# Moving the shared expert's second up product from the blocks stage into the routing stage of a mixture-of-experts kernel

## The chip, the cores and the metric

The kernel runs on one core of one Trainium2 chip. The metric is device time in microseconds (us), lower is better. One kernel launch computes everything, in float32. The text calls TensorE PE, VectorE DVE, ScalarE ACT, GpSimd POOL and SyncE SP, as the profile does.

## What is computed

The reference is a two-layer network over 256 latent and 256 context tokens of 1024 features. Each layer has a sequence mixer, a layer norm, a mixture of experts, and another layer norm. Only the mixture of experts matters here:

```python
def moe_ffn(t, router_w, router_bias, w1, w3, w2, sw1, sw3, sw2):
    scores = jax.nn.sigmoid(tf @ router_w.astype(F32))
    _, idx = lax.top_k(scores + router_bias.astype(F32), TOP_K)
    ...
    def expert_block(acc, blk):
        tok, g, e = blk
        xb = t_ext[tok]
        hb = jax.nn.silu(xb @ w1[e]) * (xb @ w3[e])
        return acc.at[tok].add((hb @ w2[e]) * g[:, None]), None
    ...
    shared = (jax.nn.silu(tf @ sw1) * (tf @ sw3)) @ sw2
    return acc[:n_tok] + shared
```

There are 64 experts with a hidden width of 256, of which each token uses 8, and one shared expert that sees every token. Layer 0 treats 512 tokens, layer 1 only the 256 latent ones.

## The kernel before

The function `moe` runs three stages for a layer, each a block of programs for the engines with a barrier between one stage and the next: nothing of a stage starts before all engines have ended the stage before.

**The routing stage** (`routing_stage`, from line 1437) turns the scores into lists. DVE picks the eight experts of each token and counts; PE adds up the ranks (lines 1566 and 1569). DVE then makes, for each tile n of 128 tokens (four tiles in layer 0, two in layer 1), a table of slots and a table of blocks; POOL marks the slots; PE multiplies the two tables, the "index products" (line 1580, 8 matmuls for a tile, f32). ACT copies the sum (line 1593), PE spreads it over the partitions (line 1585, 3 matmuls, semaphore `laid`), and DVE turns it into the lists of gather and scatter rows (lines 1547 to 1551) and then makes the gates (lines 1554 to 1557) and `sh_hidden[0]` (line 1559). PE has one more piece in the stage: between the ranks and the index products it runs `shared_up` with m = 0, which is half of the shared expert's hidden columns: 8 matmuls of 128x512 (layer 1: 128x256) for a = 0 (the w1 part) and 8 for a = 1 (the w3 part), 16 in all. A float32 matmul is two records in the profile, so these are 32 records.

**The blocks stage** (`blocks_stage`, from line 1606) runs blocks of 64 token slots, each for one expert. For a block, POOL issues two indirect gathers (line 1668), DVE transposes the gathered rows (line 1817, `blk_xT`), PE multiplies by w1 and w3 (`up_project`, line 1741), ACT and DVE make the hidden vector, PE transposes it (line 1734) and multiplies by w2 (`down_project`, line 1752), DVE copies, and POOL scatters. PE runs `up_project` of block b + 1 before `down_project` of block b. At the head of the stage PE runs `shared_up` with m = 1, the other half, in banks 5 and 6; ACT (line 1803) and DVE (line 1851) finish it to `sh_hidden[1]`. Only then comes `up_project(0, 0)`.

**The weights of the experts** are 3 MB each and lie in six slots. SP loads them, expert e in slot e mod 6. The last slot also holds the shared expert's up weights during routing. Experts 0 to 3 (layer 1: 0 to 4) are loaded before the blocks stage. There, SP loads expert 4 (in layer 0 only), then waits for `sh_up_done`, which `shared_up` with m = 1 gives, and loads expert 5. Every later expert e is loaded when the last block of expert e - 6 has been multiplied (`sp.wait_ge(y_done, end)`, line 1643). The loads are on SP's queue, the gathers and scatters on POOL's.

Of the kernel before, what the change touches and what calls it, by code (L numbers as in the profile page):

```python
# [17 lines left out]
KT = D // P  # L18
# [32 lines left out]
SLOTS = 6  # L51
# [89 lines left out]
def new_sem(g, name):  # L141
    g.n_sems += 1
    sem = g.nc.alloc_semaphore(f"{name}_{g.n_sems}")
    g.sems.append(sem)
    return sem
# [1278 lines left out]
SHARED_BANK = 5  # L1424


def shared_up(g, r, pe, l, m, n_tok):

    sh_up = r["w"][:, SLOTS - 1, 0:W13].rearrange("p (k m a c) -> p k m a c", k=KT, m=2, a=2)
    a0 = T - n_tok  # L1430
    for a in range(2):
        for k in range(KT):
            last = g.nc.tensor.matmul(g.bank[(SHARED_BANK if m else 0) + a][:, 0:n_tok], sh_up[:, k, m, a], g.xt[:, k, a0:a0 + n_tok],
                                      start=k == 0, stop=k == KT - 1)
    return last


def routing_stage(g, l, tiles, r):
# [13 lines left out]
    with ExitStack() as ctx:  # L1452
# [23 lines left out]
        with nc.Block() as block:  # L1476
# [84 lines left out]
            @block.tensor  # L1561
            def _(pe):
                pe.wait_ge(step, marks["mask"])

                for m in range(nt):
                    nc.tensor.matmul(g.bank[7][:, 0:EXPERTS], g.ones, mask[:, m], start=m == 0, stop=m == nt - 1)
                for n in range(nt):
                    for m in range(n + 1):
                        last = nc.tensor.matmul(g.bank[3][:, n * EXPERTS:(n + 1) * EXPERTS], g.upper if m == n else g.ones, mask[:, m],
                                                start=m == 0, stop=m == n)  # L1570
                last.then_inc(ranked, 1)

                pe.wait_ge(sh_loaded, 16)
                shared_up(g, r, pe, l, 0, n_tok).then_inc(sh_up_ready, 1)

                for n in range(nt):
                    pe.wait_ge(marked, n + 1)
                    pe.wait_ge(step, marks["block", n])
                    for k in range(TOPK):
                        last = nc.tensor.matmul(g.bank[4][0:SB, 0:NB], in_slot[:, n % 2, k], in_block[:, n % 2, k],  # L1580
                                                start=n == 0 and k == 0, stop=n == nt - 1 and k == TOPK - 1)
                    last.then_inc(indexed, 1)
                pe.wait_ge(listed, 1)
                for u in range(3):
                    last = nc.tensor.matmul(g.bank[2][:, u * NB:(u + 1) * NB], g.spread[:, u], listing, start=True, stop=True)
                last.then_inc(laid, 1)

            @block.scalar
            def _(act):
# [16 lines left out]
def blocks_stage(g, l, n_tok, r, v_dram, y_dram):  # L1606
# [6 lines left out]
    loaded, w = r["expert_loaded"], r["w"]  # L1613
    came_zeroed, gathers_sent, stores_sent, all_stored, loads_sent, loads_met = (new_sem(g, x) for x in (
        "came_zeroed", "gathers_sent", "stores_sent", "all_stored", "loads_sent", "loads_met"))
    sh_up_done, sh_silu_done, sh_hidden_done = (new_sem(g, x) for x in ("sh_up_done", "sh_silu_done", "sh_hidden_done"))
    experts = g.dram["experts"][l * (EXPERTS + 1) + 1:(l + 1) * (EXPERTS + 1)]
    v_quarters = v_dram.rearrange("t (q d) -> (t q) d", q=4)
    y_halves = y_dram.rearrange("r (h d) -> (r h) d", h=2)
    with ExitStack() as ctx:  # L1620
# [15 lines left out]
        with nc.Block() as block:  # L1636
            @block.sync
            def _(sp):
# [6 lines left out]
                    sp.sem_inc(loads_sent, 1)  # L1645
                    load_expert(sp, w[:, s], experts[e]).then_inc(loaded[s], 16)

                load_experts(g, sp, l, LOADED_IN_ROUTING[l], SLOTS - 1)
                sp.wait_ge(sh_up_done, 1)
                load_experts(g, sp, l, SLOTS - 1, SLOTS)  # L1650
                with sp.Fori(1, WHOLE_TURNS) as turn:
                    for s in range(SLOTS):
                        load(turn, s)
# [77 lines left out]
            def _(pe):  # L1731
# [44 lines left out]
                        with pe.Fori(first, last) as before:  # L1776
                            turn(before, s, s)

                shared_up(g, r, pe, l, 1, n_tok).then_inc(sh_up_done, 1)
                pe.wait_ge(loaded[0], 16)  # L1780
                up_project(0, 0)
                rest(0, pe.value_load(r["lasts"][0:1, 0:1], min_val=0, max_val=r["max_blocks"]), 0)
# [12 lines left out]
            def _(act):  # L1795
# [3 lines left out]
                    act.wait_ge(hidden_done, b)  # L1799
                    nc.scalar.activation(silu, g.bank[1][:, 0:P], ACT.Silu).then_inc(silu_done, 1)  # L1800

                act.wait_ge(sh_up_done, 1)
                nc.scalar.activation(sh_silu, g.bank[SHARED_BANK][:, 0:n_tok], ACT.Silu).then_inc(sh_silu_done, 1)
                turns = all_turns(act)
                act.wait_ge(up_done, 1)
# [685 lines left out]
```

## Time and profile before

| | us |
|---|---|
| Median of 3 runs | 2257.55 (2257.45 to 2257.97) |
| Profiled execution | 2240.76 |
| Its span | 2238.9 |
| Blocks stage of layer 0, PE's first matmul to SP's first issue of the next stage | 598.08 to 1208.4 |
| Blocks stage of layer 1, the same | 1635.98 to 2190.5 |

PE is busy 86% of the span, DVE 38%, POOL 29%, ACT 13%, and the mean granted clock of TensorE is 0.93 of full speed. The profiled execution is 16.8 us shorter than the median of the timed runs, and 1.86 us of it lie outside its span. Times of a row are from the span's start. A busy PE is not a PE at its peak; busy shares don't say what bounds a stage, the waits do.

### The profile page before, as it was taken

Reading aid. Unit: us, or ns where it says so; the run is one execution under the profiler, and the core shown is the slowest. Engines: PE = TensorE matmul, PEld = TensorE weight load, DVE = VectorE, ACT = ScalarE, POOL = GpSimd, SP = SyncE. Lnnn points to the kernel's source line nnn. Section 1 sums busy time; section 2 is a strip of 40 time slices with the busy share of each in tenths; the row PEclk is TensorE's granted clock in tenths of the full one; section 3 lists DMA queues with packets and bytes.
Section 4 is the critical chain, followed back from the end, with each engine's and each line's share of the span. In section 5 each row is a group of like instructions: output and inputs, shape, how many; then the busy total and the mean of one; then the engine's idle time right before and its main releaser. Section 6 shows DMA issues by size and latency. Waiting matters only on the chain. (4 is left out here: it accounts for less than half of the span.)

```text
span 2238.9 us, 31769 instructions
## 1 busy us (share of the span) xinstructions
PE 1914.4 (86%) x10720; PEld 981.2 (44%) x10721; DVE 847.2 (38%) x1771; ACT 287.4 (13%) x566; POOL 653.1 (29%) x948
## 2 busy tenths in 40 slices
PE   5999998986899889999996797697689877877894
PEld 2334444734455445555553333245455434434442
DVE  0224378835533223333332737433533222222224
ACT  2223454212000000000001200201100000000001
POOL 1000000000456546666661000000066544434430
PEclk8999999997899999999998899798799999999997
DMA  8665410232399999989984560405469999999935
GB/s 352 236 254 225 153 38 1 81 155 91 152 376 411 412 415 401 389 337 412 388 354 171 226 234 29 187 0 214 162 263 409 412 414 413 414 411 410 407 134 206
DMA packets 99718, 601.65 MB, mean 269 GB/s; under 512 B 23121, under 2 KB 23228, under 8 KB 40189
## 3 DMA queue, kind: packets, MB, share of 16 engines
q1 hardware_dynamic: 64396, 499.67, 55.2%
q0 software_dynamic: 35248, 100.98, 12.1%
q8 instruction: 50, 0.82, 0.1%
q14 instruction: 24, 0.19, 0.0%
HBM read 590.50 MB, written 51.92 MB: 287 GB/s over the span
## 5 line engine op out<-in xcount | busy, mean ns | idle before, releaser
L1741 PE MATMUL bank<-moe_w,blk_xT 128*64 128x256 f32 x5632 | 682.2, 397 | 0.1
L1741 PEld LDWEIGHTS bank<-moe_w,blk_xT 128*64 128x64 f32 x5632 | 406.2, 142 | 218.8 <-issue 31.4
L1752 PE MATMUL bank<-moe_w,xt 128*64 128x512 f32 x1408 | 332.1, 592 | 1.5 <-DVE xt L1829 1.5
L1668 POOL DMA_INDIRECT ada_rows<-v_tokens,blk_gidx x264 | 271.7, 1029 | 141.1 <-issue 135.7
L1817 DVE STREAM_TRANSPOSE blk_xT<-ada_rows 128x512 f32<-128x512 f32 x132 | 94.0, 712 | 454.4 <-PE bank L1741 434.7
L494 PE MATMUL bank<-moe_w,xt 128*128 128x512 f32 x544 | 244.9, 607 | 13.9 <-DMA moe_w<-in_odd_w_in 9.7
L1684 POOL DMA_INDIRECT y_rows<-xt,blk_sidx x176 | 179.4, 1019 | 96.7 <-issue 53.8
L1800 ACT ACTIVATE xt<-bank 128x128 f32<-128x128 f32 x174 | 48.3, 278 | 1057.4 <-PE bank L1741 1057.4
L1836 DVE COPY xt<-bank 128x512 f32<-128x512 f32 x176 | 121.8, 692 | 149.3 <-PE bank L1752 149.3
L494 PEld LDWEIGHTS bank<-moe_w,xt 128*128 128x128 f32 x544 | 103.6, 194 | 148.1 <-issue 136.3
L1752 PEld LDWEIGHTS bank<-moe_w,xt 128*64 128x64 f32 x1408 | 101.0, 137 | 127.4 <-issue 100.5
L1734 PE MATMUL bank<-base,xt 128*128 128x128 f32 x176 | 58.2, 331 | 98.8 <-DMA moe_w<-in_experts 96.9
L1734 PEld LDWEIGHTS bank<-base,xt 128*128 128x128 f32 x176 | 24.5, 139 | 243.9 <-issue 139.6
L490 PE MATMUL bank<-xt,moe_w 128*128 128x512 f32 x256 | 121.2, 623 | 3.2 <-PEq L373 3.2
L1661 POOL COPY blk_gidx<-moe_gather 128x2 uint32 (+1 forms) x176 | 31.5, 181 | 250.3 <-DVE blk_xT L1817 248.5
L1668 POOL DMA_INDIRECT blk_came<-v_tokens,blk_gidx x88 | 90.3, 1027 | 43.6 <-issue 43.6
L1220 PE MATMUL bank<-moe_w 128*128 128x512 f32 x192 | 88.1, 617 | 13.1 <-DMA router_w<-in_router_w 13.1
L1817 DVE STREAM_TRANSPOSE blk_xT<-blk_came 128x512 f32<-128x512 f32 x44 | 31.3, 712 | 136.9 <-PE bank L1741 136.9
L490 PEld LDWEIGHTS bank<-xt,moe_w 128*128 128x128 f32 x256 | 48.8, 198 | 68.8 <-issue 64.6
L1829 DVE COPY xt<-bank 128x128 f32<-128x128 f32 x174 | 49.4, 284 | 77.6 <-PE bank L1734 77.5
L260 PE MATMUL bank<-moe_w,c_act 128*2 128x512 f32 x384 | 51.0, 652 | 19.2 <-DMA moe_w<-in_ada_w 18.1
L247 POOL DMA_DIRECT2D moe_w<-in_ada_w x20 | 10.7, 533 | 191.2 <-PE bank L260 191.2
(382 smaller groups left out, 1604.9 us busy)
## 6 DMA issues: line engine op xcount, KB each, us to landing
moe_w<-in_experts SPq DMA_DIRECT2D x128, 3072.0 KB, 33.8
moe_w<-in_ada_w POOLq DMA_DIRECT2D x20, 2048.0 KB
moe_w<-y_rows SPq DMA_DIRECT2D x24, 1024.0 KB, 20.3
moe_w<-in_even_w_in SPq DMA_DIRECT2D x8, 2048.0 KB, 9.3
moe_w<-in_odd_w_in SPq DMA_DIRECT2D x7, 2048.0 KB, 12.2
moe_w<-in_ada_w SPq DMA_DIRECT2D x4, 2048.0 KB, 14.5
ada_rows<-v_tokens,blk_gidx POOLq DMA_INDIRECT x264
moe_w<-in_even_w_out SPq DMA_DIRECT2D x1, 4096.0 KB, 14.0
```

The lines of the kernel that those rows point to most:

```text
L260: last = self.g.nc.tensor.matmul(bank[32 * j:32 * j + 2, :], self.g.c_act[:, k, :], weights[:, kk, j * 512:(j + 1) * 512], start=k == 0, s ...
L490: last = nc.tensor.matmul(g.bank[n % BANKS][:, 0:b - a], w[:, k, j * P:(j + 1) * P], g.xt[:, k, a:b], start=k == 0, stop=k == KT - 1)
L494: last = nc.tensor.matmul(g.bank[n % BANKS][:], g.xt[:, k, i * P:(i + 1) * P], w[:, k, :], start=k == 0, stop=k == KT - 1)
L1220: last = nc.tensor.matmul(g.bank[u % 4][:], g.mix[:, k, i * P:(i + 1) * P], w[:, k, half * 512:(half + 1) * 512], start=k == 0, stop=k == ...
L1668: pool.indirect_dma_start(came[q][:, u], None, v_quarters, bass.IndirectOffsetOnAxis(ap=gidx[q][:, u:u + 1], axis=0), bounds_check=4 * n_t ...
L1684: pool.indirect_dma_start(y_halves, bass.IndirectOffsetOnAxis(ap=sidx[q][:], axis=0), y[:, q], None, bounds_check=2 * TOPK * n_tok - 1, oo ...
L1734: nc.tensor.transpose(g.bank[2][:, 0:P], hidden, g.ident).then_inc(hid_turned, 1)
L1741: last = nc.tensor.matmul(g.bank[1][64 * h:64 * h + 64, 0:HID], xT[:, k], w[:, s, (2 * k + h) * HID:(2 * k + h + 1) * HID], start=k == 0, ...
L1752: last = nc.tensor.matmul(g.bank[3][64 * h:64 * h + 64, :], hT[:, 64 * m:64 * m + 64], w[:, s, at:at + 512], start=m == 0, stop=m == 1)
L1817: nc.vector.transpose(xT[:].rearrange("p k (u t) -> p u k t", u=2), came[q].rearrange("p u (k t) -> p u k t", k=KT)).then_inc(xt_ready, 1)
L1829: nc.vector.tensor_copy(hT, g.bank[2][:, 0:P]).then_inc(hid_ready, 1)
L1836: nc.vector.tensor_copy(y[:, q], g.bank[3][:]).then_inc(y_ready, 1)
```

## The change

`shared_up` now takes one pair (m, a), 8 matmuls, instead of one m. In the routing stage PE runs (0, 0) and (0, 1) where it ran m = 0, then (1, 0) after half of the tiles' index products (after two of four tiles in layer 0, after one of two in layer 1), and (1, 1) behind the three spreading matmuls. The blocks stage has no `shared_up`; `sh_up_done` and the two waits for it, on SP and on ACT, are gone.

```diff
-def shared_up(g, r, pe, l, m, n_tok):
+def shared_up(g, r, m, a, n_tok):
...
-    for a in range(2):
-        for k in range(KT):
-            last = g.nc.tensor.matmul(g.bank[(SHARED_BANK if m else 0) + a][:, 0:n_tok], sh_up[:, k, m, a], g.xt[:, k, a0:a0 + n_tok],
-                                      start=k == 0, stop=k == KT - 1)
+    for k in range(KT):
+        last = g.nc.tensor.matmul(g.bank[(SHARED_BANK if m else 0) + a][:, 0:n_tok], sh_up[:, k, m, a], g.xt[:, k, a0:a0 + n_tok],
+                                  start=k == 0, stop=k == KT - 1)
...
-                shared_up(g, r, pe, l, 0, n_tok).then_inc(sh_up_ready, 1)
+                shared_up(g, r, 0, 0, n_tok)
+                shared_up(g, r, 0, 1, n_tok).then_inc(sh_up_ready, 1)
...
                 for n in range(nt):
+                    if n == nt // 2:
+                        shared_up(g, r, 1, 0, n_tok)
...
                 last.then_inc(laid, 1)
+                shared_up(g, r, 1, 1, n_tok)
...
-                load_experts(g, sp, l, LOADED_IN_ROUTING[l], SLOTS - 1)
-                sp.wait_ge(sh_up_done, 1)
-                load_experts(g, sp, l, SLOTS - 1, SLOTS)
+                load_experts(g, sp, l, LOADED_IN_ROUTING[l], SLOTS)
...
-                shared_up(g, r, pe, l, 1, n_tok).then_inc(sh_up_done, 1)
                 pe.wait_ge(loaded[0], 16)
...
-                act.wait_ge(sh_up_done, 1)
```

PE in layer 0, from the ranks of the routing stage to the first up product of the blocks stage, before. L1433 is the shared product, L1580 the index products, L1585 the spreading, the two branches are the stages' border, L1741 is `up_project`:

```order
L1569 MATMUL bank<-moe_w,base 128x64 x10
L1433 MATMUL bank<-xt,moe_w 128x512 x16
L1580 MATMUL bank<-moe_w 64x128 x32
L1585 MATMUL bank<-moe_w,base 128x128 x3
L1476 UNCONDITIONAL_BRANCH
L1730 UNCONDITIONAL_BRANCH
L1433 MATMUL bank<-xt,moe_w 128x512 x16
L1741 MATMUL bank<-moe_w,blk_xT 64x256 x16
```

The same place after, where the shared product is L1432, the index products L1582 and the spreading L1587:

```order
L1568 MATMUL bank<-moe_w,base 128x64 x10
L1432 MATMUL bank<-xt,moe_w 128x512 x16
L1582 MATMUL bank<-moe_w 64x128 x16
L1432 MATMUL bank<-xt,moe_w 128x512 x8
L1582 MATMUL bank<-moe_w 64x128 x16
L1587 MATMUL bank<-moe_w,base 128x128 x3
L1432 MATMUL bank<-xt,moe_w 128x512 x8
L1475 UNCONDITIONAL_BRANCH
L1731 UNCONDITIONAL_BRANCH
L1742 MATMUL bank<-moe_w,blk_xT 64x256 x16
```

Sixteen matmuls moved from behind the border to before it, half of them ahead of the last index products and half behind the spreading.

SP at the start of the blocks stage, before (layer 0; the first row behind the branch is expert 4, the second expert 5, which stands behind the wait for `sh_up_done`):

```order
L1637 UNCONDITIONAL_BRANCH
L212 DMA moe_w<-in_experts 128x3x2048 x2
L1651 UNCONDITIONAL_BRANCH
L1651 ISA
L1642 TENSOR_LOAD moe_ends
```

And after:

```order
L1640 UNCONDITIONAL_BRANCH
L212 DMA moe_w<-in_experts 128x3x2048 x2
L1652 UNCONDITIONAL_BRANCH
L1652 ISA
L1645 TENSOR_LOAD moe_ends
```

The rows and their order are the same; what the second load waits for (line 1649 before) is gone.

## Rows read from the trace of the kernel before

**Rows 1.** PE groups, layer 0's blocks, layer 1's; busy us, mean ns | idle before
```profile
L1734 PE MATMUL bank<-base,xt 128*128 128x128 f32 x96 | 31.4, 328 | 15.7 <-DMA moe_w<-in_experts 15.7
...
L1734 PE MATMUL bank<-base,xt 128*128 128x128 f32 x75 | 25.1, 335 | 81.2 <-DMA moe_w<-in_experts 81.2
```

**Rows 2.** Windows, layer 1, around expert 6's load; last columns: clock, DMA share, GB/s
```profile
1655.00:1661.00 6.00, 6.00 (x46) 3.15 (x46) 2.00 (x5) 0.28 (x1) 3.94 (x7) 1.00 0.29 86
1661.00:2180.00 519.00, 437.81 (x2988) 226.38 (x2990) 132.29 (x291) 20.27 (x73) 243.14 (x354) 0.94 0.95 382
```

**Rows 3.** Timeline of PE, layer 0; start, duration, line, idle before
```profile
562.62 16.41 PE L1433 MATMUL bank<-xt,moe_w 128*128 128x512 f32 x32
578.96 3.71 PE L1580 MATMUL bank<-moe_w 128*64 128x128 f32 x32
...
586.64 1.96 PE L1580 MATMUL bank<-moe_w 128*64 128x128 f32 x16 [0.75 <-DVE moe_w L1533]
588.96 0.93 PE L1585 MATMUL bank<-moe_w,base 64*128 64x128 f32 x6 [0.36 <-ACT moe_w L1593]
598.08 15.76 PE L1433 MATMUL bank<-xt,moe_w 128*128 128x512 f32 x32 [8.19 <-PEq L1476]
613.77 3.67 PE L1741 MATMUL bank<-moe_w,blk_xT 128*64 128x256 f32 x32
```

**Rows 4.** Timeline of DVE, layer 0: first list, last routing product, first transpose
```profile
591.99 0.42 DVE L1547 TENSOR_SCALAR moe_w<-bank 128x256 f32<-128x256 f32 x1
...
596.86 0.69 DVE L1559 TENSOR_TENSOR moe_sh_hidden<-moe_w,bank 128x512 f32<-128x512 f32 x1
608.75 0.71 DVE L1817 STREAM_TRANSPOSE blk_xT<-ada_rows 128x512 f32<-128x512 f32 x1 [11.20 <-DMA ada_rows<-v_tokens,blk_gidx]
```

**Rows 5.** Windows, clock as TensorE starts the blocks stage, layer 0, then 1
```profile
600.00:602.00 2.00, 2.00 (x4) 0.82 (x3) 0.00 (x0) 0.00 (x0) 0.55 (x4) 0.58 0.95 381
...
1638.00:1640.00 2.00, 2.00 (x8) 1.65 (x7) 0.00 (x0) 0.00 (x0) 0.84 (x5) 0.67 0.00 0
```

**Rows 6.** Timeline of PE, layer 1, two blocks behind a wait
```profile
1796.68 0.47 PE L1734 MATMUL bank<-base,xt 128*128 128x128 f32 x1 [3.20 <-DMA moe_w<-in_experts]
1797.08 4.98 PE L1741 MATMUL bank<-moe_w,blk_xT 128*64 128x256 f32 x32
```

**Rows 7.** Timeline of PE, layer 1
```profile
1618.17 9.18 PE L1433 MATMUL bank<-xt,moe_w 128*128 128x256 f32 x32 [1.18 <-DMA moe_w<-in_experts]
1627.28 2.85 PE L1580 MATMUL bank<-xt,h 128*64 128x96 f32 x32
1630.47 0.91 PE L1585 MATMUL bank<-moe_w,base 64*128 64x96 f32 x6 [0.33 <-ACT moe_w L1593]
1635.98 8.80 PE L1433 MATMUL bank<-xt,moe_w 128*128 128x256 f32 x32 [4.61 <-PEq L1476]
1644.85 3.67 PE L1741 MATMUL bank<-moe_w,blk_xT 128*64 128x256 f32 x32
```

**Rows 8.** Timeline of DVE, layer 1, as in rows 4
```profile
1631.48 0.36 DVE L1547 TENSOR_SCALAR moe_w<-bank 128x192 f32<-128x192 f32 x1 [0.36 <-PE bank L1585]
...
1635.04 0.42 DVE L1559 TENSOR_TENSOR moe_sh_hidden<-moe_w,bank 128x256 f32<-128x256 f32 x1
1643.99 0.71 DVE L1817 STREAM_TRANSPOSE blk_xT<-ada_rows 128x512 f32<-128x512 f32 x1 [8.53 <-DMA ada_rows<-v_tokens,blk_gidx]
```

**Rows 9.** Timeline of POOL: the stage's first gather, layer 0, then 1
```profile
602.04 1.11 POOL L1668 DMA_INDIRECT ada_rows<-v_tokens,blk_gidx  x1 [0.62 <-issue]
...
1639.70 1.14 POOL L1668 DMA_INDIRECT ada_rows<-v_tokens,blk_gidx  x1 [0.58 <-issue]
```

**Rows 10.** Timeline of SP: expert 4 in layer 0, experts 5 and 6 in layer 1
```profile
598.03 0.37 SPq L212 DMA_DIRECT2D moe_w<-in_experts  x1
...
1644.81 0.37 SPq L212 DMA_DIRECT2D moe_w<-in_experts  x1
...
1660.98 0.40 SPq L212 DMA_DIRECT2D moe_w<-in_experts  x1
```

More of the change, by code:

```diff
@@ L1615, in blocks_stage @@
         "came_zeroed", "gathers_sent", "stores_sent", "all_stored", "loads_sent", "loads_met"))
-    sh_up_done, sh_silu_done, sh_hidden_done = (new_sem(g, x) for x in ("sh_up_done", "sh_silu_done", "sh_hidden_done"))
+    sh_silu_done, sh_hidden_done = (new_sem(g, x) for x in ("sh_silu_done", "sh_hidden_done"))
     experts = g.dram["experts"][l * (EXPERTS + 1) + 1:(l + 1) * (EXPERTS + 1)]
```

## The prediction

> **What bounds the kernel now.** I first read the groups of PE by stage, since PE is the busiest engine. In layer 0's blocks, experts' loads keep PE waiting for 15.7 us in all; in layer 1's blocks for 81.2 us [rows 1]. So layer 0 is nearly bound by PE, and layer 1 by the stream of loads. Then the windows of layer 1: in the 6 us before 1661 the DMA engines are at 0.29, and from 1661 on at 0.95 for 519 us [rows 2]. SP issues expert 6's load at 1660.98 [rows 10], and it may do so only when expert 0's last block is multiplied. The stream that bounds layer 1 therefore starts when PE has done expert 0, not when expert 5's load starts: the DMA engines had already gone idle when expert 6 came. Layer 0 works in the same way, with PE in the lead. In both layers, what counts is when PE starts the first `up_project` and how fast it runs there: everything later hangs on it, through PE's own order or through `y_done`. A delay there goes to the end of the stage undiminished, and barriers carry it on.
>
> Last, the timelines at the border of the stages. In layer 0, PE's shared product runs from 598.08 to 613.84 and `up_project` starts at 613.77 [rows 3], while the gathered rows were there at 608.75 and turned at 609.46 [rows 4]. So 4.3 of its 15.8 us are exposed and the rest hides the gathers. In layer 1 it ends at 1644.78, `up_project` starts at 1644.85 [rows 7], and the transpose ended at 1644.70 [rows 8]: nothing of it is exposed. Almost all that the change takes from the head of layer 1's blocks had been free.
>
> **The product without its cover, layer 0.** Half of the moved product (8 matmuls, 16 records of 128x512) first needs a price at full clock. The granted clock is 0.58 in 600 to 602 [rows 5]: 84% of that window at half speed, so half speed until 601.7, 3.6 us from the start. Those 3.6 us did the work of 1.8, which leaves 15.76 - 1.8 = 13.96 us at full speed, 6.98 for a half. In the routing stage PE has run without a pause since 562.62 [rows 3], so I take this price. Index products of the first two tiles end at 578.96 + 3.71 = 582.67; the first half-product until 589.65. The tables of tiles 2 and 3 are then ready (the last one's product started at 586.64 before), so both run in another 3.71, until 593.36. From their end to the end of the spreading it took 589.89 - 588.60 = 1.29 [rows 3]: `laid` is at 594.65. Behind it PE needs 6.98 more, until 601.63. DVE starts its lists 0.1 later and needs the 5.56 us from 591.99 to 597.55 [rows 4], until 600.3. PE ends last: the stage ends at 601.6 instead of 597.55, 4.1 later. The rest of the 14 us goes into PE's idle time before the border, 8.19, and its waits for tables, such as the 0.75 at 586.64 [rows 3].
>
> The blocks stage starts at 602.2. From PE's start of the stage to the first transpose it was 608.75 - 598.08 = 10.67, then 0.71 for the transpose and 0.15 to PE (the layer 1 rows, 1644.70 to 1644.85): `up_project` at 613.7 against 613.77, **-0.1 us**.
>
> **The clock, both layers.** PE now has no work from 601.6 to 613.7. A block behind a wait of only 3.20 us took 4.98 for `up_project` and 0.47 for the transpose [rows 6], against 3.67 [rows 3] and a mean of 0.335 [rows 1]: 1.31 + 0.14 = **1.45 us** for each restart, and I take it in each layer. Before, the shared product took the slow clock, in layer 0 in part unseen. Bounds: 1.31 from this row, and 1.8 from the half of the 3.6 slow us of rows 5. The Trainium skill, "TensorE: Matmul & The Clock Gate", section "HAM oscillation — how this bites in real kernels", prices a restart as half the time at the lower clock. With the 3.6 and 3.4 us of rows 5 that makes 1.8 and 1.7, and the sum below 0.6 more; the rows of the restarted block are nearer to what runs here, and decide.
>
> **Layer 1.** The slow time at the stage's start ends a third of a window before 1640, at 1639.3 [rows 5], 3.35 us from PE's start; (8.80 - 1.68) / 2 = 3.56 us for half the product at full clock. Index product of tile 0: half of 2.85, until 1628.71; the half-product until 1632.27; tile 1 until 1633.70; copy and spreading took 1631.38 - 1630.13 = 1.25, so `laid` is at 1634.95 instead of 1631.38 [rows 7]. PE ends at 1638.5; DVE needs 0.1 and then 1635.46 - 1631.48 = 3.98 [rows 8], until 1639.03. Here DVE ends last, **+3.6 us**.
>
> Expert 5's load is now issued with the stage's start, since its wait is gone. This is a cost, not a gain. In layer 0, expert 4's load went out at 598.03 [rows 10] and the gather from 602.04 had its rows at 608.75, 6.71 us; in layer 1, with no load under way, from 1639.70 to 1643.99, 4.29 us [rows 4, 8, 9]. Layer 1 now looks as layer 0 did: **+2.4 us**. Together with the clock, 3.6 + 2.4 + 1.45 = 7.45.
>
> The removed waits on SP and ACT cost nothing: ACT's silu and DVE's product now run at the stage's start while the gathers are under way, and POOL's and SP's other work isn't touched. No instruction is added or taken away.
>
> **Sum.** -0.1 + 1.45 in layer 0, +7.45 in layer 1: **+8.8 us**. The profiled execution would go from 2240.76 to 2249.6. The timed median is 16.8 higher, none of which lies at these places, so **2266.4**, +0.39%. A measurement of this kernel can tell about 0.2%, 4.5 us, from no change.
>
> **Rivals.** *The gather isn't slowed.* The 2.4 us could be layer 0's own (its first gather began amid expert 4's first bytes). Then +6.4, 2263.9; without a clock loss as well, +3.5, 2261.1, within 0.2%. For it: only one pair of rows shows the difference. Against it: the DMA share was 0.95 in 600 to 602 and near zero in 1638 to 1640 [rows 5].
>
> *More gathers are slowed.* In layer 0 two loads now stand in a row, some 16 us of transfer for 6 MB at the 382 GB/s of rows 2, where the second began at 613.87 before. The first gather, or that of block 1, may lose another 2.4 us, and in layer 1 the same for block 1: up to +13.6, 2271.2. Against it: POOL issues four pairs of gathers one behind the other, and block 1's rows are needed only when block 0's slow `up_project` is through, 5 us later. The Trainium skill, "DMA: Bandwidth & Descriptors", section "Queues, rings and completion order", says that a DMA engine takes turns between queues packet by packet; by that rule a second load behind the first in SP's queue would slow a gather no more than one does, so this rival's layer 0 part would be nothing. No row here has two loads beside the first gather.
>
> *Not slower: the stream gains.* Layer 1 waits for loads, and expert 5's is issued at 1639.6 instead of 1644.81, 5.2 earlier. If the stream is bound from expert 5 on, layer 1 ends 5.2 earlier: -0.1 + 1.45 - 5.2 = -3.9, 2253.7. It decides where expert 6 is issued before expert 5's load has landed. Against it: the 0.29 before 1661 [rows 2]; expert 5 had landed and the engines waited for PE.
>
> *The products hide wholly in routing*, that is, `laid` is not delayed, because PE has more free time there than the rows say. Then layer 0 gains 4.1 and pays 1.45, layer 1 pays 2.4 + 1.45: +1.2, 2258.8. Against it: PE is in order, and the half-product stands ahead of the last index products.
>
> **Chances.** Forecast 0.58; gather not slowed 0.20 (0.04 of it without a clock loss); more gathers slowed 0.12; stream gains 0.05 (0.02 beyond 0.2%); hidden in routing 0.05. Slower: 0.58 + 0.16 + 0.12 = 0.86. Same: 0.04 + 0.03 + 0.05 = 0.12. Faster: 0.02. The range goes from 2261.0 (the clockless end of the first rival) to 2270.5, within the second: with half of that it holds 0.84.
>
> **What would show it.** In the profile after: the border of the stages at about 602 in layer 0 with PE last, and at 1639.5 plus layer 0's delay in layer 1 with DVE last; first transposes 10.7 us behind each; a clock of 0.5 at both first `up_project`s, which take about 5 us; expert 6 in layer 1 issued some 7 us later relative to the stage before. Wrong would be: a first transpose 8 us behind the border in layer 1, a first `up_project` of 3.7 us, or DMA engines that no longer go idle before expert 6.

## The result, and the profile after

| | runs | median, us | lowest to highest |
|---|---|---|---|
| before | 20 | 2258.40 | 2251.69 to 2264.82 |
| after | 20 | 2264.51 | 2259.95 to 2270.79 |

The ratio is 1.0025 (95% interval 1.0014 to 1.0035): by it the change costs 5.7 us, between 3.2 and 7.9. The two medians differ by 6.1. The forecast was 8.8. The profiled execution of after took 2266.11 us with a span of 2264.3. That is 25.4 more than the span of before's trace, four times what the medians differ by, so the two traces mustn't be subtracted as a whole; they are compared stretch by stretch. Before's trace, at 2240.76 us, also lies below all 20 timed executions of before, the lowest of which took 2251.69.

The timeline of PE in layer 0 of the changed kernel, from the first shared product to the first `up_project` (start, duration, engine, line; idle time before in brackets), which answers to rows 3:

```profile
567.29 14.93 PE L1432 MATMUL bank<-xt,moe_w 128*128 128x512 f32 x32
582.15 3.71 PE L1582 MATMUL bank<-moe_w 128*64 128x128 f32 x32
585.79 7.13 PE L1432 MATMUL bank<-xt,moe_w 128*128 128x512 f32 x16
592.86 3.71 PE L1582 MATMUL bank<-moe_w 128*64 128x128 f32 x32
596.92 0.93 PE L1587 MATMUL bank<-moe_w,base 64*128 64x128 f32 x6 [0.36 <-ACT moe_w L1596]
597.79 7.13 PE L1432 MATMUL bank<-xt,moe_w 128*128 128x512 f32 x16
617.64 5.05 PE L1742 MATMUL bank<-moe_w,blk_xT 128*64 128x256 f32 x32 [12.72 <-DVE blk_xT L1816]
```

PE's wait of 0.75 us for a table is gone, filled with the first half-product. PE ends the routing stage at 604.92. `up_project` then stands behind 12.72 us without work and takes 5.05 instead of 3.67. The same in layer 1 (rows 7):

```profile
1643.98 3.72 PE L1432 MATMUL bank<-xt,moe_w 128*128 128x256 f32 x16
1647.63 1.53 PE L1582 MATMUL bank<-xt,h 128*64 128x96 f32 x16
1649.50 0.91 PE L1587 MATMUL bank<-moe_w,base 64*128 64x96 f32 x6 [0.33 <-ACT moe_w L1596]
1650.33 3.72 PE L1432 MATMUL bank<-xt,moe_w 128*128 128x256 f32 x16
1666.80 6.11 PE L1742 MATMUL bank<-moe_w,blk_xT 128*64 128x256 f32 x32 [12.74 <-DVE blk_xT L1816]
1673.88 0.33 PE L1735 MATMUL bank<-base,xt 128*128 128x128 f32 x1 [0.98 <-DVE xt L1854]
```

The timeline of DVE, after (rows 4 and 8): the last product of the routing stage and the first transpose of layer 0, then of layer 1, and there the second transpose too, which may run when the first `up_project` is through:

```profile
602.84 0.69 DVE L1558 TENSOR_TENSOR moe_sh_hidden<-moe_w,bank 128x512 f32<-128x512 f32 x1
616.78 0.71 DVE L1816 STREAM_TRANSPOSE blk_xT<-ada_rows 128x512 f32<-128x512 f32 x1 [13.26 <-DMA ada_rows<-v_tokens,blk_gidx]
...
1654.07 0.42 DVE L1558 TENSOR_TENSOR moe_sh_hidden<-moe_w,bank 128x256 f32<-128x256 f32 x1
1665.94 0.71 DVE L1816 STREAM_TRANSPOSE blk_xT<-ada_rows 128x512 f32<-128x512 f32 x1 [11.45 <-DMA ada_rows<-v_tokens,blk_gidx]
...
1672.94 0.71 DVE L1816 STREAM_TRANSPOSE blk_xT<-ada_rows 128x512 f32<-128x512 f32 x1 [5.98 <-PE bank L1742]
```

In layer 0 PE ends the routing stage last (604.92 against DVE's 603.53), in layer 1 DVE does (1654.49 against 1654.05), both as forecast. Layer 1's first gather goes out at 1658.74 and its rows come at 1665.94, 7.20 us later instead of 4.29. The timeline of POOL has that gather, and the ninth and tenth gather of the stage, which are those of block 4:

```profile
1658.74 1.14 POOL L1669 DMA_INDIRECT ada_rows<-v_tokens,blk_gidx  x1 [0.58 <-issue]
...
1670.09 1.03 POOL L1669 DMA_INDIRECT ada_rows<-v_tokens,blk_gidx  x1 [0.85 <-POOL blk_gidx L1662]
1671.42 1.00 POOL L1669 DMA_INDIRECT ada_rows<-v_tokens,blk_gidx  x1 [0.30 <-issue]
```

SP, after, with expert 5's load right at the stage's start and expert 6's (rows 10), and the windows at both first `up_project`s and around expert 6 (last columns: clock, DMA share, GB/s; rows 2 and 5):

```profile
1654.97 0.37 SPq L212 DMA_DIRECT2D moe_w<-in_experts  x1
...
1685.36 0.39 SPq L212 DMA_DIRECT2D moe_w<-in_experts  x1
```

```profile
619.00:620.00 1.00, 1.00 (x8) 0.67 (x6) 0.00 (x0) 0.00 (x0) 0.74 (x2) 0.50 1.06 414
620.00:621.00 1.00, 1.00 (x11) 0.64 (x9) 0.00 (x0) 0.00 (x0) 0.41 (x1) 0.77 1.06 406
621.00:622.00 1.00, 1.00 (x12) 0.75 (x10) 0.00 (x0) 0.00 (x0) 0.69 (x2) 1.00 0.95 381
...
1668.00:1670.00 2.00, 2.00 (x12) 1.27 (x10) 0.00 (x0) 0.00 (x0) 1.20 (x2) 0.50 0.05 7
1670.00:1672.00 2.00, 2.00 (x14) 1.30 (x12) 0.00 (x0) 0.00 (x0) 1.61 (x2) 0.56 0.08 20
...
1654.00:1665.00 11.00, 0.06 (x1) 0.00 (x0) 0.46 (x2) 0.38 (x1) 7.51 (x13) 0.69 0.81 310
1665.00:1685.00 20.00, 17.23 (x114) 9.59 (x114) 4.85 (x11) 0.83 (x3) 10.07 (x15) 0.83 0.15 45
1685.00:2190.00 505.00, 426.64 (x2873) 219.47 (x2871) 127.03 (x281) 19.43 (x70) 240.30 (x348) 0.93 0.97 392
```

The clock is at half speed until about 620.5 in layer 0 and until about 1671.8 in layer 1. The DMA engines carry expert 5 until about 1665, at a share of 0.81. Then they wait for expert 6, at 0.15 for 20 us, where before they were at 0.29 for 6 us [rows 2]. After that layer 1 is the same stream as before, at 0.97.

### The profile page after: what moved, and what is told of

Read it like the earlier page. It is cut to its first block and busy times, and to the rows that moved or that the text cites. A ratio compares the mean times of both kernels' runs of the same rounds, so it can differ in the third digit from the quotient of the medians.

```text
span 2264.3 us, 31769 instructions
## 1 busy us (share of the span) xinstructions
PE 1926.4 (85%) x10720; PEld 985.6 (44%) x10721; DVE 844.3 (37%) x1771; ACT 287.1 (13%) x566; POOL 655.1 (29%) x948
## 5 line engine op out<-in xcount | busy, mean ns | idle before, releaser
L1735 PEld LDWEIGHTS bank<-base,xt 128*128 128x128 f32 x176 | 24.5, 139 | 249.2 <-issue 135.0
L1828 DVE COPY xt<-bank 128x128 f32<-128x128 f32 x174 | 49.2, 283 | 70.4 <-PE bank L1735 66.2
## 6 DMA issues: line engine op xcount, KB each, us to landing
moe_w<-in_even_w_out SPq DMA_DIRECT2D x1, 4096.0 KB, 14.2
```

The lines of the kernel that those rows point to most:

```text
L1735: nc.tensor.transpose(g.bank[2][:, 0:P], hidden, g.ident).then_inc(hid_turned, 1)
L1828: nc.vector.tensor_copy(hT, g.bank[2][:, 0:P]).then_inc(hid_ready, 1)
```

## The experiments

The tables below give places in us from the start of the layer's routing stage (SP's issue of the router's bias, line 1479 before), since what lies ahead of it differs from run to run. "Gather" is from the first gather to the first transpose. "Release" is when ACT's silu and DVE's second transpose start, which both wait for the end of the first `up_project`.

### Both kernels again, and each layer alone

The first two are the kernels as they are. In the other two the edit holds for one layer (ACT's wait for `sh_up_done` goes with `MOVED` in the same way):

```diff
+MOVED = (True, False)     # l0_only; (False, True) in l1_only
...
+                    if MOVED[l] and n == nt // 2:
                         shared_up(g, r, 1, 0, n_tok)
...
+                if MOVED[l]:
+                    shared_up(g, r, 1, 1, n_tok)
...
+                if not MOVED[l]:
+                    sp.wait_ge(sh_up_done, 1)
...
+                if not MOVED[l]:
+                    shared_up(g, r, 1, 0, n_tok)
+                    shared_up(g, r, 1, 1, n_tok).then_inc(sh_up_done, 1)
```

> The unchanged kernel once more, for a second trace of it. The two traces at hand differ by 25 us in span and the timed medians by 6, so the pair holds some 19 us that the change did not make. If the local readings are sound, they repeat within about 1 us apart from the phase of the clock: from the start of routing to expert 6's issue 76.2 us in layer 0 and 51.2 in layer 1, first up_project 65.6 and 35.0 after the start of routing. If the rival holds that the head of a stage itself varies by several us between executions, they don't. The span is expected near 2250 to 2258, not 2239.

> The changed kernel once more. Local readings from the start of routing to expert 6's issue: 77.4 us in layer 0, 60.4 in layer 1 (the first trace), within 1.5. Ratio to the kernel before 1.0025 (the 20 runs), by my sum of the prediction 1.0039; by the local readings of the first pair of traces (+1.2 to +2.7 and +9.3) 1.0046 to 1.0053.

> The change in layer 0 alone; layer 1 is as before. By the prediction +1.3 us (ratio 1.0006): first up_project -0.1, slow clock +1.45. By the trace after, which shows the first gather 0.9 slower and block 1 some 0.6 late, +2.7 (1.0012). By the rival that more gathers are slowed, +3.7 and more. Local reading in layer 1 as before: 51.2 us from routing start to expert 6's issue.

> The change in layer 1 alone. By the prediction +7.45 us (ratio 1.0033): border 3.6, gather 2.4, clock 1.45. By the local readings of the first pair of traces +9.3 (1.0041): border 3.9, gather 2.9, clock 2.4. By the rival that layer 1 gives part of it back later (the stream of loads catches up), the local reading is still 60 us from routing start to expert 6's issue, but the time from there to the end of the stage is shorter than before's 529.6 us and the ratio below 1.003.

Beside a median of 2262.57 for before (29 runs), after took 2267.79, ratio 1.0021 (1.0010 to 1.0032); layer 0 alone 2264.24, 1.0009 (0.9996 to 1.0021); layer 1 alone 2267.56, 1.0021 (1.0011 to 1.0031). Before with its profile took 2265.23 once.

Layer 0:

| | stage starts | gather | `up_project` starts | takes | expert 6 issued |
|---|---|---|---|---|---|
| before, first trace | 49.9 | 6.71 | 65.6 | 3.67 | 76.2 |
| before again | 48.4 | 6.73 | 65.1 | 3.67 | 75.7 |
| layer 1 alone (head of before) | 49.8 | 6.81 | 65.5 | 3.67 | 76.1 |
| after | 52.4 | 7.58 | 64.8 | 5.05 | 77.4 |
| after again | 53.6 | 7.78 | 66.2 | 5.72 | 78.8 |
| layer 0 alone | 52.2 | 7.71 | 64.7 | 5.08 | 76.7 |

Layer 1:

| | stage starts | gather | `up_project` starts | takes | release | expert 6 issued | stage ends |
|---|---|---|---|---|---|---|---|
| before, first trace | 26.1 | 4.29 | 35.0 | 3.67 | 38.8 | 51.2 | 580.7 |
| before again | 26.3 | 4.28 | 35.2 | 3.67 | 43.1 | 58.4 | 587.6 |
| layer 0 alone (head of before) | 26.4 | 4.26 | 35.3 | 3.67 | 43.2 | 58.5 | 587.7 |
| after | 30.0 | 7.20 | 41.9 | 6.11 | 48.0 | 60.4 | 590.8 |
| after again | 30.1 | 6.90 | 41.6 | 6.16 | 47.8 | 60.2 | 590.9 |
| layer 1 alone | 31.1 | 6.81 | 42.6 | 5.00 | 47.6 | 60.0 | 589.3 |

Layer 1 alone costs 4.8 us, clear of noise, and layer 0 alone isn't told from nothing; so most of the cost is layer 1's, as forecast, though the two intervals overlap. The surprise is in the first three rows of layer 1: the trace on which the prediction rested is the odd one. In the other two with the head of before, `up_project` starts and ends where it did, and yet its release comes some 4.2 us late. The timeline of before again, layer 1, PE, then ACT and DVE:

```profile
1662.77 3.67 PE L1741 MATMUL bank<-moe_w,blk_xT 128*64 128x256 f32 x32
1671.58 0.47 PE L1734 MATMUL bank<-base,xt 128*128 128x128 f32 x1 [5.13 <-issue]
1671.99 6.41 PE L1741 MATMUL bank<-moe_w,blk_xT 128*64 128x256 f32 x32
...
1670.64 0.28 ACT L1806 ACTIVATE xt<-bank 128x128 f32<-128x128 f32 x1 [7.60 <-remote]
...
1670.64 0.71 DVE L1817 STREAM_TRANSPOSE blk_xT<-ada_rows 128x512 f32<-128x512 f32 x1 [7.14 <-remote]
```

The last matmul record ends at 1666.44. ACT waits for nothing but its signal, and starts at 1670.64. In the first trace it started 0.04 us behind the last matmul, which ended at 1648.52 [rows 7]:

```profile
1648.56 0.28 ACT L1806 ACTIVATE xt<-bank 128x128 f32<-128x128 f32 x1 [3.36 <-PE bank L1741]
```

The late release costs 4.2 us, and the pause behind it lets the clock fall (1.00 in 1668 to 1670, 0.50 in 1671 to 1676), so that the next `up_project` takes 6.41 instead of 3.67. Together expert 6 goes out 7.1 us later than in the first trace (58.4 to 58.5 against 51.2, less the 0.2 by which `up_project` started later). In layer 1 the changed head doesn't pay this: its release is within 0.04 us of the last matmul. (In layer 0 of the first trace after, ACT's silu comes 0.65 late.) What POOL does meanwhile in before again, the ninth and tenth gather of the stage:

```profile
1668.97 1.02 POOL L1668 DMA_INDIRECT ada_rows<-v_tokens,blk_gidx  x1 [0.85 <-POOL blk_gidx L1661]
1670.30 1.00 POOL L1668 DMA_INDIRECT ada_rows<-v_tokens,blk_gidx  x1 [0.30 <-issue]
```

The release at 1670.64 falls into the tenth. In after the tenth is over at 1672.42, before the last matmul ends at 1672.91.

### Does expert 5's load hold the release, and the gather?

One candidate was that expert 5's load and block 1's gather meet. In `before_late5` and `after_late5` that load also waits until the first two blocks are transposed; in `load5_at_first_rows` until the first is (in the changed kernel the one call that loads both experts is split for it):

```diff
+                sp.wait_ge(xt_ready, 2)     # 1 in load5_at_first_rows
                 load_experts(g, sp, l, SLOTS - 1, SLOTS)
```

> The kernel before, but expert 5's load also waits until the rows of blocks 0 and 1 are transposed. In the second trace of before and in that of the kernel with the change in layer 0 only, layer 1's block 1 waited for its rows until 8.7 us after block 0's (43.1 and 43.2 us after routing started, against 38.8 in the first trace of before), while expert 5's 3 MB ran. Theory: the load is issued at the very moment the gather of block 1 is, and when it gets in first, the gather waits for most of the load; this costs before some 7 us in most executions. Then layer 1's expert 6 is issued at 51.2 us after routing starts instead of 58.4, and the timed ratio is near 0.998 (-4.7 us, two executions in three). Rival: the late rows have another cause (the gather itself), then the reading stays at 58.4 in most traces and the ratio at 1.000.

> The changed kernel, but expert 5's load waits until the rows of blocks 0 and 1 are transposed. Theory: the first gather in layer 1 takes 4.3 us again instead of 6.9 to 7.2, and in layer 0 6.7 instead of 7.6 to 7.8; expert 6 in layer 1 goes out 2.7 us sooner, at 57.6 us after routing starts, in layer 0 at about 77. Timed: 3.6 us below the changed kernel, ratio to before near 1.0007. Rival (the load costs the gather nothing): both readings as in the changed kernel, 60.3 and 77.4 to 78.8.

> The changed kernel, but expert 5's load waits until block 0's rows are transposed: it goes out 5.0 us behind the first gather, as it does in before, without any shared product near it. Theory of the collision: layer 1's first gather takes 4.3 us, and block 1's rows come late, so that block 1's transpose starts over 8 us behind block 0's; expert 6 in layer 1 goes out at 60 us or more after routing starts, later than with the load held for block 1 too (57.6). Rival: block 1's rows are in time (about 6.8 us behind block 0's, when the slow up_project ends), expert 6 at 57.6.

| | layer 0 gather | layer 1 gather | `up_project` ends | release | expert 6, layer 0 | layer 1 | time, ratio |
|---|---|---|---|---|---|---|---|
| before, load held to block 1 | 6.79 | 4.28 | 40.2 | 44.1 | 76.0 | 58.2 | 2262.47, 0.9994 (0.9979 to 1.0009) |
| after, load held to block 1 | 6.72 | 4.32 | 46.3 | 47.1 | 78.3 | 59.5 | 2268.97, 1.0023 (1.0006 to 1.0041) |
| after, load held to block 0 | 6.84 | 4.30 | 44.8 | 46.1 | 78.4 | 58.6 | 2262.21, one run |

Before ran at 2262.74 beside them (29 runs). Two things follow. The load isn't what makes the release late: held until 44.9, behind the release, it left it 3.9 us late. The candidate fell. The expectations for the changed kernel, expert 6 at 57.6 or at 60 and more, were both missed, at 59.5 and 58.6. But the load is what slows the gathers: with it held, layer 1's gather is back at 4.3 us, and layer 0's at 6.7 to 6.8 instead of 7.6 to 7.8. So the 2.4 us of the prediction are shown, and a second load in the row costs layer 0's gather another 0.9, which the sum did not have. Yet the hold gained little: expert 6 went out 0.7 us earlier in layer 1 when held to block 1 and 1.6 earlier when held to block 0, and the time of the first, the one timed often enough, shows nothing. With the load held to block 1 the first `up_project` took 6.21 us in layer 0 and 6.26 in layer 1, against 5.05 and 6.11 in after: the slow clock took back a part.

The run of before with the held load shows one thing more. Its release comes at 1669.89, and this is the window of the 3 us ahead of it, with the DMA engines at 0.01 and 1 GB/s:

```profile
1666.80:1669.80 3.00, 0.00 (x0) 0.00 (x0) 0.00 (x0) 0.00 (x0) 1.84 (x4) 1.00 0.01 1
```

So next to nothing was being transferred that could have held the release. The 1.84 us of the row are POOL's, nearly all of it the issuing of gathers.

### Is it the clock that lengthens the first `up_project`?

Unread matmuls keep PE at work through its pause, 12 at the start of each blocks stage of the changed kernel:

```diff
+                for _ in range((12, 12)[l]):
+                    nc.tensor.matmul(g.bank[7][:], g.ident, g.base[:, 0:512], start=True, stop=True)
                 pe.wait_ge(loaded[0], 16)
```

> The changed kernel with 12 matmuls of 128x512 on the identity into an unused bank at the head of PE's blocks stage (10.4 us at full clock; nothing reads them), so that PE is busy until about a us before the first rows come. Theory of the clock: the granted clock stays at 1.0 there, the first up_project takes 3.67 us instead of 5.0 to 5.7 in layer 0 and 5.0 to 6.2 in layer 1, expert 6 goes out 1.6 and 2.1 us sooner (76 to 77 and 58.2 after routing starts); timed 3.7 us below the changed kernel, ratio to before near 1.0007. Rival: the slow first up_project comes from its data or weights (their load still under way) and stays above 5 us.

The timeline of PE, layer 0, then layer 1 (L1781 is the filling):

```profile
601.08 10.54 PE L1781 MATMUL bank<-base 128*128 128x512 f32 x24 [0.30 <-PEq L1475]
613.46 3.67 PE L1742 MATMUL bank<-moe_w,blk_xT 128*64 128x256 f32 x32 [1.85 <-DVE blk_xT L1818]
...
1668.92 3.67 PE L1742 MATMUL bank<-moe_w,blk_xT 128*64 128x256 f32 x32 [1.35 <-issue]
1675.97 0.33 PE L1735 MATMUL bank<-base,xt 128*128 128x128 f32 x1 [3.37 <-DVE xt L1856]
```

The clock is shown as the cause: with PE busy, both first `up_project`s take 3.67 us. In layer 0 expert 6 goes out at 75.3, 2.1 us earlier than in after. In layer 1 the faster product ends at 46.8, but the release comes at 49.2, 2.4 us late, and expert 6 at 61.6, later than in after (60.3). Of that, 1.1 us is a stage that began later, at 31.2 instead of 30.1; counted from the stage's start expert 6 goes out after 30.5 us in this run and after 30.4 and 30.1 in the two with the changed kernel. The whole took 2272.48, ratio 1.0033 (1.0015 to 1.0051), no gain. Working faster into the place where the release is held brought nothing there. Layer 0 shows that the place alone doesn't decide: there `up_project` ended 12.1 us behind the first gather, and the release wasn't late.

### Is the release held for a time, or until a time?

Four such matmuls in layer 1 of the kernel before, between the shared product and `up_project`:

```diff
                 shared_up(g, r, pe, l, 1, n_tok).then_inc(sh_up_done, 1)
+                for _ in range((0, 4)[l]):
+                    nc.tensor.matmul(g.bank[7][:], g.ident, g.base[:, 0:512], start=True, stop=True)
```

> The kernel before with 4 matmuls of 128x512 into an unused bank (3.5 us, nothing reads them) between layer 1's shared product and its first up_project. Three traces with the head of before show ACT and DVE released 3.9 to 4.2 us behind the last matmul of that up_project, 13.0 us behind the first gather each time, and the block after it at the slow clock (6.4 us). Theory A, a floor: whatever holds the signal back ends 13.0 us behind the first gather, 43.1 after routing starts, wherever the up_project ends. Then the first up_project starts at 38.7 instead of 35.2, ends at 42.4, the release stays at 43.1, the next block is at full clock, and expert 6 is issued some 2.7 us sooner, 55.6 instead of 58.4, although PE has more to do. Theory B, a delay that follows the up_project: release at 46.6, expert 6 at 61.9. Theory C, the signal is late by the gathers' rows of block 1: as B or later.

`up_project` ended 3.2 us later than in before again (42.1 against 38.9), the release came at 44.5 instead of 43.1, and expert 6 at 58.6 instead of 58.4 to 58.5. Neither expectation was met: the release was not there by 43.1, and it was not late by 4.2 but by 2.4. Still, 3.6 us of added work at the head of layer 1 moved the point that matters by 0.2 us. That alone shows that the delay of a head does not go to the end undiminished. The time was 2258.17, one run.

In all runs whose first `up_project` of layer 1 ended less than 12.1 us behind the first gather, except the first trace and those with held gathers below, the release came 12.1 to 14.4 us behind the first gather, 0.7 to 4.2 us late. In the three with the changed head of the first section it ended 12.7 to 14.2 us behind, and the release came at once. In layer 0 it ends 15.4 to 16.4 us behind in before, and the release isn't late. In the first 10.3 of these us POOL issues the eight gathers of blocks 0 to 3, one each 1.3 us, and between 11.3 and 13.7 the two of block 4.

### POOL's gathers of the later blocks

The gathers of blocks 2 and 3, in both layers of the kernel before, wait until blocks 0 and 1 are transposed:

```diff
                 for q in range(DEPTH):
+                    if q == 2:
+                        pool.wait_ge(xt_ready, 2)
                     gather(q, q)
```

> The kernel before, but POOL issues the gathers of blocks 2 and 3 only when block 1's rows are transposed, that is, when the first up_project has ended, in both layers. Theory: the signal of layer 1's first up_project is held back by the gathers that POOL issues at that moment. Then it is released as its last matmul ends, 38.9 us after routing starts, the next block is at full clock, and expert 6 goes out at 51.2 to 54 (block 2's rows can be up to 3 us late) instead of 58.4; in layer 0 a wait of up to 3 us for block 2's rows is new. Timed ratio 0.998 to 1.000. Rival: the release is late by 4 us again, since the gathers have nothing to do with it; expert 6 at 58 to 61, ratio 1.000 to 1.003.

The timeline of that run, layer 1, PE, ACT and DVE:

```profile
1666.62 3.67 PE L1743 MATMUL bank<-moe_w,blk_xT 128*64 128x256 f32 x32
1671.27 0.33 PE L1736 MATMUL bank<-base,xt 128*128 128x128 f32 x1 [0.98 <-DVE xt L1857]
1671.53 3.67 PE L1743 MATMUL bank<-moe_w,blk_xT 128*64 128x256 f32 x32
...
1670.33 0.28 ACT L1808 ACTIVATE xt<-bank 128x128 f32<-128x128 f32 x1 [3.42 <-PE bank L1743]
...
1670.34 0.71 DVE L1819 STREAM_TRANSPOSE blk_xT<-ada_rows 128x512 f32<-128x512 f32 x1 [2.97 <-PE bank L1743]
...
1677.09 0.71 DVE L1819 STREAM_TRANSPOSE blk_xT<-ada_rows 128x512 f32<-128x512 f32 x1 [5.16 <-DMA ada_rows<-v_tokens,blk_gidx]
```

The release is 0.04 us behind the last matmul, the next product runs at full speed, expert 6 goes out at 52.8 instead of 58.4, and layer 1's stage ends at 584.2 instead of 587.6, though block 2's rows now come late (the wait of 5.16 at 1677.09). In layer 0, where the first release was not late, the hold only costs: expert 6 at 76.9 instead of 76.0, the stage's end at 677.0 instead of 670.6 to 673.2. The time agrees with the two cancelling: 2263.75, ratio 1.0001 (0.9989 to 1.0013), beside 2262.34 for before (21 runs).

### A version that beats both

The halving itself is not bad, only what was moved. Here the blocks stage stays as before, and the halved product is the one that was in the routing stage: (0, 0) where it was, (0, 1) behind `laid`. ACT then copies the list before the silu:

```diff
                 shared_up(g, r, 0, 0, n_tok)
-                shared_up(g, r, 0, 1, n_tok).then_inc(sh_up_ready, 1)
...
                 last.then_inc(laid, 1)
+                shared_up(g, r, 0, 1, n_tok).then_inc(sh_up_ready, 1)
...
-                act.wait_ge(sh_up_ready, 1)
-                nc.scalar.activation(silu, g.bank[0][:, 0:n_tok], ACT.Silu).then_inc(sh_silu_ready, 1)
                 act.wait_ge(indexed, nt)
                 nc.scalar.activation(listing, g.bank[4][0:SB, 0:NB], ACT.Copy).then_inc(listed, 1)
+                act.wait_ge(sh_up_ready, 1)
+                nc.scalar.activation(silu, g.bank[0][:, 0:n_tok], ACT.Silu).then_inc(sh_silu_ready, 1)
```

> A version that leaves the blocks stage as in the kernel before and halves the shared product that the routing stage already had: its a = 0 half ahead of the index products, its a = 1 half behind the spreading matmuls, where PE was idle 8.2 us in layer 0 and 4.6 in layer 1; ACT copies the list ahead of its silu. By the rows of before the lists are laid 5 to 6 us sooner in layer 0 and 0.9 in layer 1, and DVE still ends last: the blocks stage starts at 44.5 to 45 instead of 49.5 us after routing starts in layer 0, at 25.4 instead of 26.3 in layer 1. Timed -5.5 us against before, ratio 0.9976, some 11 us below the changed kernel. Rival: the half behind the lists ends last, or DVE's ops slow down beside POOL's, and nothing is gained: 1.000.

It took 2256.54 beside 2262.34 for before (ratio 0.9980, 0.9970 to 0.9989); the changed kernel stood at 1.0021 to 1.0025 beside before. Layer 0's stage starts at 47.8, not at the expected 44.5 to 45, and expert 6 goes out at 73.1, 2.9 earlier than in before; in layer 1 at 57.1, 1.3 earlier, with a release still 3.3 us late. In layer 0, where its `up_project` now ends 13.6 us behind the first gather, the release is 0.9 late too. The last run holds the gathers of blocks 2 and 3 as well, in layer 1 alone (`if l and q == 2`):

> The halved first product of the run before, and in layer 1 alone the first gathers of blocks 2 and 3 held until the first two blocks are transposed. Theory (gathers that POOL issues while the first up_project ends hold its signal back): in layer 1 the first up_project's release comes within 0.1 us of its last matmul, some 38.5 us behind the start of routing instead of 41.8, expert 6's load goes out near 52 instead of 57.1, and the blocks stage ends 3 us earlier, near 583.5; layer 0 as with the halved product alone (73.1 for expert 6). Timed near 0.9967 of before. Rival (what layer 0 lost with held gathers was chance, and layer 1's gain as well): no change to the halved product alone, 0.998, with layer 1's stage end near 586.5. Second rival: the later gathers of blocks 2 and 3 make PE wait, and the time is that of before.

2255.55 beside 2263.26 (17 runs), ratio 0.9969 (0.9957 to 0.9980). The expected places were met: expert 6 at 52.8 (52 expected), the stage's end at 584.2 (583.5) against 586.4 without the hold. The timeline, layer 1, PE, ACT, DVE:

```profile
1655.92 3.67 PE L1759 MATMUL bank<-moe_w,blk_xT 128*64 128x256 f32 x32 [1.74 <-DVE blk_xT L1838]
...
1659.63 0.28 ACT L1827 ACTIVATE xt<-bank 128x128 f32<-128x128 f32 x1 [5.03 <-PE bank L1759]
...
1661.09 0.71 DVE L1838 STREAM_TRANSPOSE blk_xT<-ada_rows 128x512 f32<-128x512 f32 x1 [5.01 <-DMA ada_rows<-v_tokens,blk_gidx]
```

ACT is released 0.04 us behind the last matmul. DVE waits 1.5 us longer, but for the rows of block 1. Expert 5's load now goes out earlier, beside that gather; that it is what slows it wasn't tested in this version. The intervals of the two versions overlap, so that the second is better than the first rests on the places of layer 1, not on the times.

## Why the prediction was right in its sign and too large

Means and single values are those of the two tables of the first experiments: three runs with the changed head, and for the head of before three in layer 0 and the two behind the first trace in layer 1. The ends of the stages of both layers are compared without the first trace of before.

| step | forecast, us | measured, us |
|---|---|---|
| layer 0, start of the stage | +4.1 | +3.3 (means 49.4, 52.7) |
| layer 0, gather | 0 | +0.9 (means 6.75, 7.69) |
| layer 0, start of `up_project` | -0.1 | -0.15 (means 65.4, 65.25) |
| layer 0, clock | +1.45 | +1.4, +2.1, +1.4 |
| layer 0, expert 6 | +1.35 | +1.6 (means 76.0, 77.6) |
| layer 0, end of the stage | +1.35 | not seen (673.2, 672.0; 667.8, 675.2, 672.6) |
| layer 1, start of the stage | +3.6 | +3.7, +3.7, +4.8 |
| layer 1, gather | +2.4 | +2.5 to +2.9 |
| layer 1, clock | +1.45 | +2.4, +2.5, +1.3 |
| layer 1, expert 6 | +7.45 | +1.8 (means 58.4, 60.2) |
| layer 1, end of the stage | +7.45 | +2.7 (means 587.6, 590.3) |

*The head of layer 0* went as forecast within a few tenths. The start of `up_project` was right by two errors: the stage began 0.8 us earlier than worked out, and the gather took 0.9 more. The second is the layer 0 part of the rival "more gathers are slowed", which had 2.4. The runs with the load held show that the second load costs this 0.9. The Trainium skill, "DMA: Bandwidth & Descriptors", section "Queues, rings and completion order", has a DMA engine take turns between queues packet by packet. By that rule a second load in the same queue would cost the gather nothing more, and the measured 0.9 us doesn't bear this out.

*The clock.* The cause was right, and the filling shows it. The size was too low in layer 1, where it was 1.3 to 2.5 us. By the windows after, half speed lasted from 617.64 to some 620.5 in layer 0 and from 1666.80 to some 1671.8 in layer 1, 2.9 and 5.0 us, and the prices were 1.38 and 2.44. The row that the prediction took (1.31, rows 6) was at the low end. The Trainium skill, "TensorE: Matmul & The Clock Gate", section "HAM oscillation — how this bites in real kernels", takes half of the slow time, and the trace agrees; what differed was how long the slow time lasted.

*The head of layer 1* had each term in the right order of size: 4.1, 2.7 and 2.1 on average instead of 3.6, 2.4 and 1.45. Against the first trace of before expert 6 goes out 9 us later, more than the 7.45.

*The step that failed* is the one that all others hung on: that "a delay there goes to the end of the stage undiminished", taken with rows 7 and 8 as what before does. Before does not do that as a rule. In the runs after the first (before again, and layer 0 alone) it loses 7.1 us itself between the first `up_project` and expert 6, by a release that comes late and a clock that falls meanwhile. The change moves `up_project` past the time in which the release is held, and so takes that loss away while it adds its own 9: +1.8 at expert 6 and +2.7 at the stage's end remain. With layer 0's 1.6 that makes 3.4 to 4.4, against 5.7 and 4.7 measured, whose intervals reach down to 3.2 and 2.3. The rest isn't placed, and layer 0's 1.6 can't be seen at the end of its stage either, where single executions differ by 7 us. The prediction's other sentence, that none of the 16.8 us between its trace and the median lies at these places, fails with it: 7.1 us do. So the time fell into the stated range in part by luck. Held against the trace that the sum was made from, the two heads cost 9 and 1.6 us, more than the 8.8; a loss of before that the sum did not know brought the difference down.

*The other rivals.* "The gather isn't slowed" and "the products hide wholly in routing" fell by the tables. "The stream gains" fell too: the DMA engines idle ahead of expert 6, now for 20 us instead of 6.

*What stays open* is how POOL holds the release, and whether POOL alone does. That the late release at the head goes away when POOL has only four gathers to issue until then was seen in two runs of two, and the count in the last section ties late releases to POOL's issuing in thirteen traces. The semaphore itself is late, not its way to ACT: by the traces' record of semaphores `up_done` goes up 8.84 us behind the first gather in the first trace of before and 12.99 behind it in before again, each time 0.02 us before ACT starts. Since ends of matmuls are modelled in the profile, it can't be said whether PE finished late or only raised its semaphore late. And why the first trace of before had no late release isn't known.

## What to carry to other kernels

Before a small change is worked out from one trace, look whether that execution is a usual one: here it was 16.8 us shorter than the median, shorter than every timed execution of it, and the difference was said to lie elsewhere without a row that showed it. Work that "exposes nothing" may keep an engine's clock up and keep a product out of a crowded moment, so ask what the engine does in the time it now has free. A serial head may be shortened by splitting its longest piece around the step that others wait for, and leaving the rest where it hides a transfer.

## What the runs showed that had not been expected

A signal from PE was seen by ACT and DVE at the same time, 0.7 to 4.2 us behind the last matmul, while POOL was issuing its first gathers in a row, or within 0.8 us behind the tenth of them.

This isn't a matter of the stage's head alone. Take for each of the 176 blocks of a trace the time from the last record of its `up_project` to ACT's silu, which is 0.05 us where nothing holds it. In the first trace of before it is under 0.1 us in all 176. In the thirteen other traces it is over 0.1 us in 1453 of 2288, 0.8 us in the median. And it goes with POOL: where POOL was issuing a gather or scatter as the last matmul ended, or stood less than 0.5 us between two of them, 1414 of 1613 releases were late; elsewhere 39 of 675. The first trace has 119 blocks of the first kind, and none was late. So the trace on which the prediction rested is another sort of execution in both layers, not only in one release.

One more thing sets that trace apart: it holds 17653 updates of semaphores, the thirteen others 14382 to 14605, with 31769 instructions in it and in each of the others that adds none. Whether the profile's own recording plays a part in the late releases wasn't tested; it is a rival to POOL as the sole cause.

The groups of PE in the middle of layer 0's blocks, of before again and of after; in the first trace of before the wait for DVE's L1823 is missing and that for loads was 15.7:

```profile
L1734 PE MATMUL bank<-base,xt 128*128 128x128 f32 x100 | 33.1, 331 | 28.1 <-DVE xt L1823 14.2 <-DMA moe_w<-in_experts 12.3 <-DVE xt L1855 1.0
```

```profile
L1735 PE MATMUL bank<-base,xt 128*128 128x128 f32 x100 | 32.9, 329 | 21.7 <-DMA moe_w<-in_experts 12.2 <-DVE xt L1822 6.8 <-DVE xt L1854 1.6
```

From the start of routing to the end of the blocks stage, layer 0 took 660.6 us in the first trace of before and 673.2 in the second, 12.6 more; layer 1 took 6.8 more. That is most of the 24.5 us between the two executions (2240.76 and 2265.23). A restart of TensorE's clock cost 1.3 to 2.6 us, for the same product of 3.67 us behind pauses of 10 to 13 us.
